# Keys normed and turned once, and brought to the two halves of the partitions by transfers inside SBUF

## The chip, the cores and the metric

One Trainium2 chip, all 8 cores. Each core makes the outputs of 256 of the 2048 prompt rows and of one of the 8 sampled sequences; nothing goes from core to core, so each makes the keys and values of all 2048 rows for itself. The metric is the device time of the slowest core in microseconds (us), as the median of several runs.

## The reference

One layer of a hybrid decoder. h = rms(x) * (1 + scale) + shift is multiplied with one wide matrix, which gives queries, keys, values and gates for two attention branches: a differential one (2 x 4 heads of 64 for the keys, a) and a forgetting one (8 heads of 64, b). What the change is about, the keys:

```
z = h @ w_in
q_a, k_a, v_a, gate_a, q_b, k_b, v_b, f_b, gate_b, m_a, m_b = split(z)
k_a = rms(k_a.reshape(B, T, 2, H_A, DH_A)) * g_k_a
k_b = rms(k_b.reshape(B, T, H_B, DH_B)) * g_k_b
...
s = einsum('bqhd,bkhd->bhqk', q, k) * DH ** -0.5      # then softmax, times v
```

SEQ = 2048, D_MODEL = 1024, 8 key heads of 64 in each branch, all in float32. The normed keys are outputs too.

## The kernel before

**Order.** program() runs own_rows (queries and gates of the core's own rows), then keys_and_values(k, 0), attention_a, keys_and_values(k, 1), attention_b, sample and merge. Each is a block of its own: the next begins when every queue of the last is done. The change touches the two keys_and_values stages. r = 0 is the first stage, r = 1 the second.

**Products in two parts.** Every float32 operand is kept as a rounded part (HI, "high") and the rest (LO, "low"), and a product is the sum of three matmuls (split_product, L199, the matmul at L203).

**A tile.** A stage walks over 16 tiles of 128 rows (j = 0 to 15). In tile j, PE multiplies h (8 slices of 128) with the key columns (keys_product, 24 matmuls of 512 columns), turns the heads of the tile before (Heads.turn, L387), then multiplies with the value columns (values_product: 24 matmuls of 512 columns, in the second stage 48 of 256 and 264). The steps around it:
- SP loads x transposed (load_x, L1283; two rooms, 512 KB in pieces of 512 bytes), in the first stage also the tile's rows (load_row, L870, 512 KB).
- DVE: modulate (L1065) multiplies x by the scale; h_low (L1069) takes the rest. ACT: h_high (L983) rounds; in the first stage row_squares (L975).
- DVE: evict_keys (L345) takes the keys out of PSUM with bias_k, ACT squares them (L350), DVE sums (L359, L361), POOL takes the root (L366), DVE norms (Heads.norm, L379).
- Heads.norm writes every head twice, side by side: 128 x 1024. Heads.turn makes 8 transposes of 128 x 128, one a head, so that the 64 channels of a head come to stand on partitions 0 to 63 and again on 64 to 127. ACT's keys_high (L993) rounds all of it into k.keys; DVE's keys_low (L1102) overwrites partitions 64 to 127 with the rests. k.keys is [128, 8 heads, 2048]: above the rounded part of a head, below its rest.
- evict_values (L1092), values_high (L989) and values_low (L1096) make the values' parts, which SP stores to DRAM.

**DVE's order** in tile j: evict_values(j-1), h_low(j+1), modulate(j+2), evict_keys(j), values_low(j-1), sum, keys_low(j-1), norm. **ACT's**: values_high(j-1), h_high(j+1), row_squares(j+2), square, keys_high(j-1). **PE's**: keys_product(j), turn, values_product(j), and in tiles 3 to 10 of the first stage ada_product for the residual's gate.

**SP's queue.** It waits and issues in the order of the program; a wait holds all that stands behind it. Per tile:

```
load_row(j + 2)                          # first stage; waits for row_squared
load_x(k, sp, r, j + XR)                 # after a wait for h_low, j + 1
raw <- w_ada                             # first stage, tiles 1 to 8; waits for PE's gate_used ("gate load")
stores(j)                                # key rows, value rows (32 KB each), then the values store: 512 KB, waits for v_low
```

Of the kernel before, what the change touches and what calls it, by code (L numbers as in the profile page):

```python
# [16 lines left out]
P = 128  # L17
F32 = mybir.dt.float32
F32R = mybir.dt.float32r
BF16 = mybir.dt.bfloat16  # L20
I32 = mybir.dt.int32
ALU = mybir.AluOpType
# [7 lines left out]
TILES = SEQ // P  # L30
# [34 lines left out]
class Chain:  # L65


    def __init__(self, sem):
        self.sem, self.n = sem, 0
# [231 lines left out]
class Heads:  # L301
# [4 lines left out]

    def __init__(self, k, ctx, tag, sampled, room=None):
        sb, ps, sem = tools(k, ctx, tag)
        self.k, self.sampled = k, sampled
        room = sb("room", [P, 4 * W]) if room is None else room  # L310
        self.z, self.sq = room[:, 0:W], room[:, W:2 * W]
        self.normed = room[:, 2 * W:4 * W].rearrange("p (u c d) -> p u c d", u=U, c=2)
        self.tail_room = sb("tail", [P, W])
        self.tail = self.tail_room[0:NT, :]
        self.ss, self.rstd = sb("ss", [P, U]), sb("rstd", [P, U])
        self.turned_ps = ps("heads_turned", [P, U, P])
        self.S = sems(sem, "done tail_moved joined copied squared summed mean_done rstd_done normed turned high_done low_done gained")
        if room.shape[1] > 4 * W:
            self.out = room[0:RUN, 4 * W:6 * W].rearrange("p (b u d) -> p b u d", b=2, u=U)
# [48 lines left out]
    def norm(self, dve, n, outs_before=None):  # L368
# [7 lines left out]
        if n in self.sampled:  # L376
            ins = self.k.nc.vector.tensor_tensor(self.single(pn).rearrange("p (u d) -> p u d", d=DH), z, r.to_broadcast([pn, U, DH]), ALU.mult)
        else:
            ins = self.k.nc.vector.tensor_tensor(self.normed[:], z.unsqueeze(2).to_broadcast([P, U, 2, DH]),  # L379
                                                 r.unsqueeze(3).to_broadcast([P, U, 2, DH]), ALU.mult)  # L380
# [6 lines left out]
    def turn(self, pe, n):  # L387
        pe.wait_ge(self.S["normed"], n + 1)
        if n:
            pe.wait_ge(self.S["low_done"], n)  # L390
        tr = self.k.nc.tensor.transpose
        if n in self.sampled:
            for p in range(HA):
                last = tr(self.turned_ps[:, p, 0:NT], self.single(NT)[:, p * P:(p + 1) * P], self.k.ident[0:NT, 0:NT])
        else:
            for u in range(U):
                last = tr(self.turned_ps[:, u, :], self.normed[:, u, :, :].rearrange("p c d -> p (c d)"), self.k.ident[:])
        last.then_inc(self.S["turned"], 1)

    def gain_out(self, pool, n, g):  # L400
# [376 lines left out]
def keys_and_values(k, r):  # L777
# [7 lines left out]
    with ExitStack() as ctx:  # L785
# [6 lines left out]
        room = k.w_raw[:].rearrange("p r c -> p (r c)")[:, RAW * WIDTH[1] - 6 * W:RAW * WIDTH[1]]  # L792
        H = Heads(k, ctx, f"kvk{r}", (0,), room)
        H.out_stored = [lasting(k, f"keys{r}{b}") for b in range(2)]
        w = [sb("w_hi", [P, KD, WC], F32R), sb("w_lo", [P, KD, WC], F32R)]
        v_row, v_full = sb("v_row", [P, 2 * W], F32R), sb("v_full", [P, 2, W])
        v_tail = v_full[0:NT, 1, :]
        bias_k, bias_v = sb("bias_k", [P, W]), k.row_room[:, 0:WC - W] if r else sb("bias_v", [P, WC - W])
        choose = v_row[0:PAIR_SHIFT, 0:P].bitcast(F32)
# [43 lines left out]
        def await_low(eng, kt):  # L843
            if kt in POOL_KTS:
                eng.wait_ge(S["w_low_pool"], POOL_KTS.index(kt) + 1)
            else:
# [3 lines left out]
                      "row_in row_squared row_mean row_root modulated h_high h_low v_done v_made v_high v_low vs_done v_tail v_joined v_stored "  # L850
                      "chosen moved spread kept logits_made")
        v_out_stored = [lasting(k, f"values{r}{b}") for b in range(2)]
# [3 lines left out]
        with nc.Block() as block:  # L856
            @block.sync
            def _(sp):
# [13 lines left out]
                def stores(n):  # L872
# [8 lines left out]
                    else:  # L881
                        sp.wait_ge(S["v_joined"], 1)
                        sp.dma_start(v_dst[rows], k.v_s[:, r, :]).then_inc(S["v_s_stored"], 16)

                if r == 0:
                    load_x(k, sp, r, 0)
# [6 lines left out]
                for j in range(TILES):  # L893
# [13 lines left out]
                    if j in GATE_LOAD:  # L907
# [6 lines left out]
                        sp.dma_start(raw[:, kt % GRING, :], t["w_ada"][kt * P:(kt + 1) * P, 2 * D:3 * D]).then_inc(gate_in[kt % GRING], 16)  # L914
                    stores(j)
                sp.wait_ge(S["v_done"], LAST)
                sp.wait_ge(H.S["done"], LAST + 1)
                for n in range(2):
                    load_queries(k, sp, r, n)
                if r:  # L920
# [7 lines left out]
                    sp.dma_start(k.f_parts.rearrange("a h (t p) -> (h t) a p", p=P), f_parts).then_inc(S["rows_stored"], 16)  # L928
                stores(TILES)
                if r:  # L930
                    sp.wait_ge(S["rows_stored"], 16)
                    sp.wait_ge(S["logf_stored"], 32)
# [32 lines left out]
            def _(act):  # L965
# [25 lines left out]
                def keys_high(j):  # L991
                    act.wait_ge(H.S["turned"], j + 2)
                    a.activation(k.keys[:, :, j * P:(j + 1) * P], H.turned_ps[:], ACT.Copy, scale=k.gains[:, G_K[r]:G_K[r] + 1]).then_inc(H.S["high_done"], 1)  # L993

# [59 lines left out]
            def _(dve):  # L1054
# [43 lines left out]
                def keys_low(j):  # L1098

                    dve.wait_ge(H.S["high_done"], j + 1)  # L1100
                    dst = k.keys[DH:P, :, j * P:(j + 1) * P]
                    v.scalar_tensor_tensor(dst, H.turned_ps[DH:P], k.gains[DH:P, G_K[r]:G_K[r] + 1], dst.bitcast(F32),  # L1102
                                           ALU.mult, ALU.subtract).then_inc(H.S["low_done"], 1)
# [1169 lines left out]
```

## Time and profile before

| | |
|---|---|
| median of 3 runs | 957.79 us (957.47 to 989.18) |
| profiled execution, its own time | 961.68 us |
| its span, slowest core (core 3) | 959.9 us |
| spans of the 8 cores | 938.6 to 959.9 us |
| granted TensorE clock, mean per core | 0.915 to 0.925 |
| PE / DVE / ACT / POOL busy | 84% / 58% / 36% / 20% |

The profile is of one execution, taken on every core; unless a group names another, its rows are of core 3. Times in a timeline are us from the start of the span. PE is TensorE's matmuls, PEld its weight loads, DVE VectorE, ACT ScalarE, POOL GpSimd, SPq the queue of SyncE that issues transfers. L with a number is a line of the kernel; a helper's operations all have the helper's line. weights_raw is also the room of the keys' heads (z, sq and normed), kvk_heads_turned the transposes' PSUM, key_x_room the room of x, kv_v_row the values' parts. The first stage lies at about 190 to 428 us, the second at 512 to 742.

### The profile page before, as it was taken

To read this page: it belongs to the slowest core of one execution; us is meant where nothing else is said; L and a number is where in the kernel's file an instruction comes from. 1 tells how busy PE (TensorE), PEld (TensorE's weight loads), DVE (VectorE), ACT (ScalarE), POOL (GpSimd) and SP (SyncE) were. 2 spreads that over 40 slices of the span, in tenths; PEclk is the share of its full clock that TensorE was granted. 3 is DMA by queue.
4 is the path that set the end of the run, shared out by engine and by line. 5 is a ranking of instruction groups with operands and counts; after the bars stand their busy time and mean duration, and the time that the engine had idled before them with its cause. 6 is when DMAs were issued, how large, how long until landed. Compare 5 with 4: busy or idle time off the path is not lost. (4 is left out here: it accounts for less than half of the span.)

```text
span 959.9 us, 11862 instructions; the slowest of 8 cores (938.6 to 959.9 us)
## 1 busy us (share of the span) xinstructions
PE 806.9 (84%) x4541; PEld 656.2 (68%) x4541; DVE 560.8 (58%) x896; ACT 343.6 (36%) x566; POOL 189.4 (20%) x162
## 2 busy tenths in 40 slices
PE   2588788649999999977867999999995688868798
PEld 0155788625877777865656699999984477653498
DVE  0377443035755567648886477666664467764574
ACT  2155444134323233325544322222223266634031
POOL 0122111114422223220003232222221322000200
PEclk9698799968999999997987999999998799978799
DMA  8984498192735655259542033333313555422641
GB/s 260 246 259 98 99 236 179 42 236 73 220 99 173 182 162 159 91 159 232 168 132 86 25 97 96 94 94 94 94 50 122 162 147 155 113 80 111 185 169 46
DMA packets 107629, 132.58 MB, mean 138 GB/s; under 512 B 7032, under 2 KB 82568, under 8 KB 106396
## 3 DMA queue, kind: packets, MB, share of 16 engines
q1 hardware_dynamic: 83764, 113.70, 42.0%
q10 hardware_dynamic: 21248, 10.71, 4.1%
q0 software_dynamic: 2560, 7.41, 2.7%
q8 instruction: 36, 0.59, 0.3%
q14 instruction: 21, 0.17, 0.1%
HBM read 104.23 MB, written 27.57 MB: 137 GB/s over the span
## 5 line engine op out<-in xcount | busy, mean ns | idle before, releaser
L203 PE MATMUL kv_v<-kv_w_hi,key_h_room 128*128 128x512 f32 (+2 forms) x768 | 183.4, 324 | 1.1 <-DVE kv_v_full L1092 1.1
L203 PE MATMUL kv_k<-kv_w_hi,key_h_room 128*128 128x512 f32 x512 | 173.8, 406 | 1.4 <-DVE key_h_room L1069 1.4
L203 PEld LDWEIGHTS kv_v<-kv_w_hi,key_h_room 128*128 128x128 f32 x768 | 129.5, 189 | 12.8 <-issue 1.2
L203 PE MATMUL kv_v<-kv_w_lo,key_h_room 128*128 128x512 f32 (+2 forms) x384 | 123.4, 321 | 0.0
L203 PEld LDWEIGHTS kv_k<-kv_w_hi,key_h_room 128*128 128x128 f32 x512 | 98.7, 193 | 30.5 <-issue 5.5
L366 POOL TENSOR_TENSOR kvk_rstd<-kvk_rstd,keep_neg_half 128x8 f32<-128x8 f32 (+1 forms) x34 | 57.7, 1698 | 250.1 <-DVE kvk_rstd L361 250.1
L203 PE MATMUL kv_k<-kv_w_lo,key_h_room 128*128 128x512 f32 x256 | 103.0, 402 | 0.0
L1069 DVE TENSOR_TENSOR key_h_room<-key_x_room,key_h_room 128x1024 fp32r<-128x1024 f32 x32 | 42.9, 1342 | 64.3 <-ACT key_h_room L983 64.3
L203 PEld LDWEIGHTS kv_v<-kv_w_lo,key_h_room 128*128 128x128 f32 x384 | 72.9, 190 | 5.6
L989 ACT ACTIVATE kv_v_row<-kv_v_full 128x512 fp32r<-128x512 f32 x32 | 20.2, 631 | 156.9 <-DVE kv_v_full L1092 113.4
L203 PE MATMUL own_g<-own_h_hi,own_w_hi 128*128 128x260 f32 x192 | 57.9, 302 | 13.1 <-DVE own_w_lo L552 7.6
L552 DVE TENSOR_TENSOR own_w_lo<-own_raw,own_w_hi 128x512 fp32r<-128x512 f32 x64 | 44.4, 740 | 26.9 <-ACT own_w_hi L547 26.2
L1065 DVE TENSOR_TENSOR key_x_room<-key_x_room,keep_modT 128x1024 f32<-128x1024 f32 x32 | 40.7, 1273 | 29.3 <-DMA key_x_room<-in_xT_keys 28.9
L203 PE MATMUL own_g<-own_h_lo,own_w_hi 128*128 128x260 f32 x192 | 57.1, 297 | 0.0
L203 PE MATMUL own_g<-own_h_hi,own_w_lo 128*128 128x260 f32 x192 | 56.6, 295 | 0.0
L203 PEld LDWEIGHTS kv_k<-kv_w_lo,key_h_room 128*128 128x128 f32 x256 | 49.5, 193 | 10.4
L350 ACT ACTIVATE weights_raw<-weights_raw 128x512 f32<-128x512 f32 x32 | 20.2, 632 | 99.4 <-DVE weights_raw L345 99.4
L408 POOL TENSOR_TENSOR weights_raw<-weights_raw,keep_gain_rows 16x512 f32<-16x512 f32 (+1 forms) x34 | 45.4, 1334 | 48.1 <-DVE weights_raw L379 46.5
L1675 DVE TENSOR_TENSOR attb_p_parts<-attb_t,attb_p_parts 128x512 fp32r<-128x512 f32 x48 | 33.0, 688 | 29.8 <-ACT attb_p_parts L1622 24.8
L203 PEld LDWEIGHTS own_g<-own_h_hi,own_w_hi 128*128 128x128 f32 x192 | 38.8, 202 | 14.4 <-DVE own_w_lo L552 8.6
L1730 PE MATMUL attb_acc<-attb_p_parts,attb_v 128*128 128x256 f32 (+1 forms) x128 | 35.8, 383 | 12.6 <-DVE attb_p_parts L1675 12.2
L1102 DVE SCALAR_TENSOR_TENSOR key_keys<-kvk_heads_turned,keep_gains,key_keys 64x1024 fp32r<-64x1024 f32 x32 | 41.3, 1291 | 7.4 <-ACT key_keys L993 4.4
(311 smaller groups left out, 1658.3 us busy)
## 6 DMA issues: line engine op xcount, KB each, us to landing
own_raw<-in_w_in SPq DMA_DIRECT2D x64, 256.0 KB, 9.5
key_x_room<-in_xT_keys SPq DMA_DIRECT2D x32, 512.0 KB, 6.0
scratch_values<-kv_v_row SPq DMA_DIRECT2D x32, 512.0 KB, 3.1
own_raw<-in_w_ada SPq DMA_DIRECT2D x8, 1024.0 KB, 11.5
key_x_room<-in_x_keys SPq DMA_DIRECT2D x16, 512.0 KB, 6.0
attb_v<-scratch_values ACTq DMA_DIRECT2D x6, 1024.0 KB
weights_raw<-in_w_in SPq DMA_DIRECT2D x8, 516.0 KB, 9.8
weights_raw<-in_w_in SPq DMA_DIRECT2D x8, 512.0 KB, 11.3
```

Of the source, the lines that this page charges most:

```text
L203: ins = k.nc.tensor.matmul(out, left(lp, kt), right(rp, kt), start=first and n == 0, stop=last and n == len(terms) - 1, skip_group_check=True)
L350: self.k.nc.scalar.activation(self.sq[:], self.z[:], ACT.Square).then_inc(self.S["squared"], 1)
L366: self.k.nc.gpsimd.tensor_tensor(self.rstd[0:pn, :], self.rstd[0:pn, :], self.k.neg_half[0:pn, 0:U], ALU.pow).then_inc(self.S["rstd_done"], 1)
L408: self.k.nc.gpsimd.tensor_tensor(self.out[0:rows, n % 2, :, :], rows_in, gain, ALU.mult).then_inc(self.S["gained"], 1)
L552: nc.vector.tensor_tensor(w[c % 2][LO][:, kt, :], raw[:, x % RAW, :], w[c % 2][HI][:, kt, :].bitcast(F32), ALU.subtract).then_inc(S["w_low ...
L989: a.activation(v_part[HI], v_like(j), ACT.Copy).then_inc(S["v_high"], 1)
L1065: v.tensor_tensor(tile, tile, k.modT[:, KD:2 * KD, 0:1].to_broadcast([P, KD, P]), ALU.mult).then_inc(S["modulated"], 1)
L1069: v.tensor_tensor(h[j % 2][LO][:], x[:, j % XR, :, :], h[j % 2][HI][:].bitcast(F32), ALU.subtract).then_inc(S["h_low"], 1)
L1102: v.scalar_tensor_tensor(dst, H.turned_ps[DH:P], k.gains[DH:P, G_K[r]:G_K[r] + 1], dst.bitcast(F32), ALU.mult, ALU.subtract).then_inc(H.S[ ...
L1675: v.tensor_tensor(p_parts[:, n % 2, LO, :], t_ps[:, n % 2, :], p_parts[:, n % 2, HI, :].bitcast(F32), ALU.subtract).then_inc(S["p_low"], 1)
L1730: last = mm(acc[:, h % 2, :, rows], v_parts[h % 2][:, kt, :], p_parts[:, n % 2, :, cols], start=kt == 0, stop=kt == TILES - 1, skip_group_ ...
```

## The change

For the keys' Heads, copies = 1: norm writes every head once (128 x 512), and turn makes 4 transposes of 128 x 128, one for a pair of heads: the even head (0, 2, 4, 6) of a pair comes to stand on partitions 0 to 63, the odd one on 64 to 127. The turned PSUM room of 8 x 128 columns is now two rooms, used in turn, and turn waits for keys_low of the tile but one before. keys_high rounds the 4 pairs (128 x 512) into the places of the even heads in k.keys: for the even head that is the right place, for the odd one it is the wrong half. keys_low writes the rests (128 x 512) into a new room k_lo, after a wait that the transfers of the tile before have landed (k_placed). Three transfers from SBUF to SBUF, 128 KB each in pieces of 512 bytes, put the rest right: the odd heads' rounded part across to partitions 0 to 63 of their own places (the crossing), the odd heads' rests to 64 to 127 of the same places, and, once the crossing has landed, the even heads' rests over what the crossing has read. place_keys issues them in SP's queue, for the tile before, behind the stores of each tile; after the last stores it places the last tile and waits until all have landed. bias_k moves to the room that norm's second copies had.

```diff
-        self.normed = room[:, 2 * W:4 * W].rearrange("p (u c d) -> p u c d", u=U, c=2)
+        self.normed = room[:, 2 * W:(2 + copies) * W].rearrange("p (u c d) -> p u c d", u=U, c=copies)
...
-        self.turned_ps = ps("heads_turned", [P, U, P])
+        self.turned_ps, self.turn_rooms = ps("heads_turned", [P, U, P]), 3 - copies
...
-            ins = self.k.nc.vector.tensor_tensor(self.normed[:], z.unsqueeze(2).to_broadcast([P, U, 2, DH]),
+            ins = self.k.nc.vector.tensor_tensor(self.single(P).rearrange("p (u d) -> p u d", d=DH), z, r.to_broadcast([P, U, DH]), ALU.mult) \
+                if self.copies == 1 else self.k.nc.vector.tensor_tensor(self.normed[:], z.unsqueeze(2).to_broadcast([P, U, 2, DH]),
...
-        if n:
-            pe.wait_ge(self.S["low_done"], n)
+        if n + 1 >= self.turn_rooms + 1:
+            pe.wait_ge(self.S["low_done"], n + 1 - self.turn_rooms)
...
+        elif self.copies == 1:
+            for p in range(HA):
+                last = tr(self.turned(n)[:, p, :], self.single(P)[:, p * P:(p + 1) * P], self.k.ident[:])
...
+    def turned(self, n):
+        return self.turned_ps[:, HA * (n % 2):HA * (n % 2) + HA, :]
...
-        H = Heads(k, ctx, f"kvk{r}", (0,), room)
+        H = Heads(k, ctx, f"kvk{r}", (0,), room, copies=1)
...
+        k_lo, bias_k = sb("k_lo", [P, HA, P], F32R), room[:, 3 * W:4 * W]
...
+                def place_keys(j):
+
+                    cols = slice(j * P, (j + 1) * P)
+                    sp.wait_ge(H.S["high_done"], j + 1)
+                    sp.dma_start(k.keys[0:DH, 1:U:2, cols].bitcast(F32), k.keys[DH:P, 0:U:2, cols].bitcast(F32)).then_inc(S["k_crossed"], 16)
+                    sp.wait_ge(H.S["low_done"], j + 2)
+                    sp.dma_start(k.keys[DH:P, 1:U:2, cols].bitcast(F32), k_lo[DH:P].bitcast(F32)).then_inc(S["k_placed"], 16)
+                    sp.wait_ge(S["k_crossed"], 16 * (j + 1))
+                    sp.dma_start(k.keys[DH:P, 0:U:2, cols].bitcast(F32), k_lo[0:DH].bitcast(F32)).then_inc(S["k_placed"], 16)
...
                     stores(j)
+                    if j:
+                        place_keys(j - 1)
...
                 stores(TILES)
+                place_keys(LAST)
+                sp.wait_ge(S["k_placed"], 32 * TILES)
...
-                    a.activation(k.keys[:, :, j * P:(j + 1) * P], H.turned_ps[:], ACT.Copy, scale=k.gains[:, G_K[r]:G_K[r] + 1]).then_inc(H.S["high_done"], 1)
+                    a.activation(k.keys[:, 0:U:2, j * P:(j + 1) * P], H.turned(j + 1), ACT.Copy, scale=k.gains[:, G_K[r]:G_K[r] + 1]).then_inc(H.S["high_done"], 1)
...
-                    dst = k.keys[DH:P, :, j * P:(j + 1) * P]
-                    v.scalar_tensor_tensor(dst, H.turned_ps[DH:P], k.gains[DH:P, G_K[r]:G_K[r] + 1], dst.bitcast(F32),
+                    if j:
+                        dve.wait_ge(S["k_placed"], 32 * j)
+                    v.scalar_tensor_tensor(k_lo[:], H.turned(j + 1), k.gains[:, G_K[r]:G_K[r] + 1], k.keys[:, 0:U:2, j * P:(j + 1) * P].bitcast(F32),
                                            ALU.mult, ALU.subtract).then_inc(H.S["low_done"], 1)
```

## Rows read from the trace of the kernel before

**Rows 1.** The page, busy us, share of the span and instructions of an engine.

```profile
PE 806.9 (84%) x4541; PEld 656.2 (68%) x4541; DVE 560.8 (58%) x896; ACT 343.6 (36%) x566; POOL 189.4 (20%) x162
```

**Rows 2.** The view of the cores: span and granted clock.

```profile
core 3: 959.9 us, clock 0.915
core 4: 951.8 us, clock 0.923
```

**Rows 3.** Busy time by windows (PE, PEld, DVE, ACT, POOL, clock, DMA share, GB/s).

```profile
560.00:700.00 140.00, 140.00 (x915) 126.89 (x914) 94.60 (x118) 37.58 (x48) 34.27 (x25) 1.00 0.31 92
150.00:160.00 10.00, 7.49 (x61) 7.08 (x59) 2.74 (x5) 3.02 (x7) 1.08 (x2) 1.00 1.04 215
```

**Rows 4.** Timeline of one tile of stage two: start, us, engine, line, operation.

```profile
612.81 1.03 PEld L397 LDWEIGHTS kvk_heads_turned<-keep_ident,weights_raw 128*128 128x128 f32 x8
613.24 0.75 DVE L345 SCALAR_TENSOR_TENSOR weights_raw<-kv_k,keep_roots,kv_bias_k 128x512 f32<-128x512 f32 x1 [0.68 <-PE kv_k L203]
...
614.57 1.10 ACT L993 ACTIVATE key_keys<-kvk_heads_turned,keep_gains 128x1024 fp32r<-128x1024 f32 x1
614.62 0.34 SPq L880 DMA_DIRECT2D scratch_values<-kv_v_row  x1
...
615.01 0.43 SPq L1283 DMA_DIRECT2D key_x_room<-in_xT_keys  x1
...
623.53 1.22 DVE L1065 TENSOR_TENSOR key_x_room<-key_x_room,keep_modT 128x1024 f32<-128x1024 f32 x1
...
625.01 1.03 PEld L397 LDWEIGHTS kvk_heads_turned<-keep_ident,weights_raw 128*128 128x128 f32 x8
```

**Rows 5.** DMA view, median us to landing: stage two (cores 3, 6, 4), then stage one's quiet tiles.

```profile
scratch_values<-kv_v_row SPq DMA_DIRECT2D x12, 512.0 KB, 3.1
key_x_room<-in_xT_keys SPq DMA_DIRECT2D x11, 512.0 KB, 5.0
...
scratch_values<-kv_v_row SPq DMA_DIRECT2D x12, 512.0 KB, 3.8
key_x_room<-in_xT_keys SPq DMA_DIRECT2D x11, 512.0 KB, 5.7
...
key_x_room<-in_xT_keys SPq DMA_DIRECT2D x11, 512.0 KB, 6.9
...
key_x_room<-in_xT_keys SPq DMA_DIRECT2D x3, 512.0 KB, 6.2
...
scratch_values<-kv_v_row SPq DMA_DIRECT2D x2, 512.0 KB, 3.3
key_x_room<-in_xT_keys SPq DMA_DIRECT2D x2, 512.0 KB, 6.9
```

**Rows 6.** Timeline of stage one: evict_keys in two gate tiles and in two quiet ones.

```profile
309.72 0.75 DVE L345 SCALAR_TENSOR_TENSOR weights_raw<-kv_k,keep_roots,kv_bias_k 128x512 f32<-128x512 f32 x1
...
322.64 0.75 DVE L345 SCALAR_TENSOR_TENSOR weights_raw<-kv_k,keep_roots,kv_bias_k 128x512 f32<-128x512 f32 x1
...
368.24 0.75 DVE L345 SCALAR_TENSOR_TENSOR weights_raw<-kv_k,keep_roots,kv_bias_k 128x512 f32<-128x512 f32 x1
...
380.30 0.75 DVE L345 SCALAR_TENSOR_TENSOR weights_raw<-kv_k,keep_roots,kv_bias_k 128x512 f32<-128x512 f32 x1 [0.83 <-issue]
```

**Rows 7.** DMA view: 237 to 245 us, then stage one's value rows from 240 to 360.

```profile
key_x_room<-in_xT_keys SPq DMA_DIRECT2D x1, 512.0 KB, 6.8
...
out_v_a<-kv_v_full SPq DMA_DIRECT2D x10, 32.0 KB, 5.4
```

**Rows 8.** DMA view, with little in the queue: 548 to 556 us and 737 to 745.

```profile
key_x_room<-in_xT_keys SPq DMA_DIRECT2D x1, 512.0 KB, 4.1
...
scratch_f_parts<-weights_raw SPq DMA_DIRECT2D x1, 192.0 KB, 2.1
```

**Rows 9.** Timeline: the last values store of stage one, the first of attention_a.

```profile
425.41 0.34 SPq L880 DMA_DIRECT2D scratch_values<-kv_v_row  x1
...
428.89 0.39 SPq L1360 DMA_DIRECT2D atta_v_hi<-scratch_values  x1
```

More of the change, by code:

```diff
@@ L301, with __init__ @@
 class Heads:
-    def __init__(self, k, ctx, tag, sampled, room=None):
+    def __init__(self, k, ctx, tag, sampled, room=None, copies=2):
         sb, ps, sem = tools(k, ctx, tag)
-        self.k, self.sampled = k, sampled
+        self.k, self.sampled, self.copies = k, sampled, copies
         room = sb("room", [P, 4 * W]) if room is None else room
         self.z, self.sq = room[:, 0:W], room[:, W:2 * W]
-        self.normed = room[:, 2 * W:4 * W].rearrange("p (u c d) -> p u c d", u=U, c=2)
+        self.normed = room[:, 2 * W:(2 + copies) * W].rearrange("p (u c d) -> p u c d", u=U, c=copies)
         self.tail_room = sb("tail", [P, W])
@@ L797, in keys_and_values @@
         v_tail = v_full[0:NT, 1, :]
-        bias_k, bias_v = sb("bias_k", [P, W]), k.row_room[:, 0:WC - W] if r else sb("bias_v", [P, WC - W])
+        k_lo, bias_k = sb("k_lo", [P, HA, P], F32R), room[:, 3 * W:4 * W]
+        bias_v = k.row_room[:, 0:WC - W] if r else sb("bias_v", [P, WC - W])
         choose = v_row[0:PAIR_SHIFT, 0:P].bitcast(F32)
@@ L850, in keys_and_values @@
                       "row_in row_squared row_mean row_root modulated h_high h_low v_done v_made v_high v_low vs_done v_tail v_joined v_stored "
-                      "chosen moved spread kept logits_made")
+                      "k_crossed k_placed chosen moved spread kept logits_made")
         v_out_stored = [lasting(k, f"values{r}{b}") for b in range(2)]
```

## The prediction, made before the changed kernel was run

> **What bounds the kernel now.** I read the page first, then the cores, the busy windows, the timeline of one tile, and the DMA view. The page says that PE is busy for 84% of the span [rows 1]. The change touches only the two stages that make keys and values, so the question is what ends a tile there. In 140 us of the second of them PE is busy for all 140 us at a granted clock of 1.00 [rows 3]. A tile lasts 12.20 us, from the eight transposes of the heads at 612.81 to those at 625.01 [rows 4]. DVE (94.60 of 140 us) and ACT (37.58) have room [rows 3]. In the first stage a tile lasts 12.92 us while ada_product runs in it and 12.06 us after that [rows 6]. So both stages are bound by PE, and what leaves PE there leaves the span, as long as nothing else becomes longer than PE's tile.
>
> What could: the x load of tile j+2. It leaves SP at 615.01, after the values store at 614.62 [rows 4], and lands 5.0 us later [rows 5], at 620.0. DVE modulates that tile only at 623.53 [rows 4]. So 3.5 us are to spare in each tile. The slowest core is core 3 with 959.9 us; core 4 has 951.8 [rows 2]. Core 4's die has slower transfers: there the x load lands after 5.7 us on core 6 and 6.9 on core 4, and the values store after 3.8 instead of 3.1 [rows 5].
>
> **What goes.** Eight transposes take 1.03 us [rows 4]; four take half, so PE loses 0.51 us a tile, 32 tiles: 16.4 us if PE stays the bound. DVE's norm, keys_low and ACT's keys_high get half the elements per partition. I take 0.75 us for keys_low, from evict_keys, the 512-wide operation of the same kind out of PSUM [rows 4], and about 0.6 for keys_high (half of its 1.10, with a little over). All of that lies beside PE's products, so by itself it is worth nothing inside a tile; only in the second stage's tail, where the norm stands in a chain from DVE to SP, do I count 0.5 us. The second room for turned heads is worth nothing either: it only shortens a wait of PE, and PE has no idle time here [rows 3]. The move of bias_k costs nothing, it is only another address. DVE's new wait for k_placed is for transfers sent a tile earlier; they land about 8 us before it, and behind it would stand norm and everything for the next tile.
>
> **What comes.** Three transfers of 128 KB per tile, and three new waits in SP's queue, ahead of the next tile's row load, x load, gate load and stores: for high_done, for low_done, and for k_crossed, the landing of the first transfer. The first two are nearly met when SP arrives. The third is a full round trip of a DMA, and the next x load stands behind it. This makes a loop: x load lands, modulate, evict_keys, values_low, values store, crossing, its landing, third transfer, x load of the next tile. PE is not in it. Its length, from evict_keys to evict_keys:
> - evict_keys to the values store: 614.62 - 613.24 = 1.38 us [rows 4].
> - The store's landing V: 3.1 us on core 3, 3.8 on core 6 [rows 5].
> - The crossing is issued at about 2.0 us (keys_high starts at 1.33, takes 0.6), behind the store's 512 KB in the same queue. No transfer between two places of SBUF is in this trace. Alone, 192 KB in pieces of 512 bytes landed in 2.1 us [rows 8], so I estimate 1.8 for 128 KB. But a small store behind a large load lands late: 32 KB took 5.4 us behind the gate load [rows 7]. I take 0.15 us after the store's landing. Bounds: at 3.8 us if the store doesn't hold it (0.85 less on core 3, 1.5 less on core 6), and 1.0 more if reading and writing the same memory is slow.
> - SP sees it and issues the third transfer: 0.05 + 0.40.
> - The x load. Today it has the values store ahead of it; then it has one or two of the 128 KB transfers. With nearly nothing ahead it landed in 4.1 us [rows 8], today in X = 5.0. I take X - 0.4 (bounds: 4.1, and core 4's 6.9).
> - From landing to evict_keys, modulate with the hand-over: 1.2.
>
> Sum: V + X + 2.8. In the second stage this is 3.1 + 5.0 + 2.8 = 10.9 us on core 3, less than PE's new 11.7: there the gain of 0.5 stands. With core 6's numbers it is 3.8 + 5.7 + 2.8 = 12.3: 0.1 more than today.
>
> In the first stage the row load goes ahead of the x load, 0.45 more. In its quiet tiles X is 6.2 on core 3 and 6.9 (V 3.3) on core 6 [rows 5]: 12.6 and 13.5 us, against 12.06. In the gate tiles the gate load now runs ahead of the stores, since SP waits for PE's gate_used. Once the loop is longer than PE's tile, that wait is long met and the gate load follows the x load. When the three loads went out together in that order X was 6.8 [rows 7]; nothing is taken off it: V + X + 3.65 = 13.6 and, with V of 3.8, 14.3, against 12.92.
>
> The x load stands behind a placing for j = 2 to 13, 12 tiles a stage; in the first, 7 have the gate and 5 are quiet. The other 8 tiles of both stages gain 0.5 each: -4.1.
>
> At each stage's end the third transfer must land before the block closes. Today the values store leaves at 425.41 and the next stage starts at 428.89 [rows 9], 0.4 after the landing. Then: crossing 0.15 later, and a third transfer of 1.8: 2.0 us a stage, +4.0 (bounds 0 and 8). The second stage's end has the same order.
>
> The sum, core 3: 12 x (-0.5) + 5 x 0.5 + 7 x 0.65 - 4.1 - 0.5 + 4.0 = +0.5, a span of 960.4. Core 4, given the latencies of core 6, the middle of its die: 12 x 0.1 + 5 x 1.4 + 7 x 1.35 - 4.1 - 0.5 + 4.0 = +17.1, 951.8 + 17.1 = 968.9. Core 4 becomes the slowest. The profiled execution took 961.7 us for a span of 959.9, 1.8 around it, and the median of the runs is 957.8, 3.9 less. So 968.9 + 1.8 - 3.9 = 966.8; I forecast **967 us**.
>
> Two rules of the Trainium skill bear on it. "DMA: Bandwidth & Descriptors", in its section on the anatomy of one DMA, puts one transfer at 2.0 us plus its bytes over 436 GB/s, 2.3 us for 128 KB; [rows 8] with 2.1 us for 192 KB is below that, and by the page each stage's end would be an estimated 0.5 us later, 968 in all. The same page, on queues, rings and completion order, says that the semaphore increment lands only after every earlier write of that DMA engine. That speaks against this change: the crossing would be reported only after the values store, and the bound without holding, on which the first rival rests, falls away. The trace has no pair on the path of this change; [rows 7] agree with it.
>
> **The rivals.**
> First, PE stays the bound: the crossing isn't held by the store, and x loads land in 4 to 5 us because their queue is empty. For it: core 3's loop in the second stage is already below PE's tile, and four of eight cores have such latencies. Against it: the first stage, with two or three loads a tile. Price: 32 x -0.51 - 0.5 + 2 to 4 = -13 to -15 on core 3: **943 to 945**, faster, but by less than 2%. It decides where V + X stays below 8.9 in stage two and 8.3 in stage one.
> Second, on the other side, the x loads of the slow die don't speed up: on core 4 X is 6.9 in stage two. V + X + 2.8 = 13.5, +1.3 x 12 = 16; and if stage one's loads there are slower by the same 1.2, its tiles are 14.7 and 15.5, +2.6 x 12 = 31; with -0.6 of the rest: +46, **996 us**. For it: that is what core 4 shows now. Against it: a core that waits shifts in time against its neighbours, and may get out of their way. It decides from about half a microsecond a tile above my sum.
> Third, the clock falls. PE would wait 1 to 2 us a tile. If half of 12 tiles' 11.2 us ran at 1.2 instead of 2.4 GHz it would cost up to 12 x 5.6 = 67 less the waits: over **1000**. Against it: in a stretch where PE was busy for only 7.49 of 10 us the granted clock was still 1.00 [rows 3].
> Fourth, the change doesn't do what it says for the time: the loop comes out at PE's old tile, gain and wait cancel, and the two ends leave **958 to 962**. It is the near edge of my forecast and counted in it.
>
> **Chances.** The forecast, 955 to 978: 0.58. First rival 0.17, second 0.20, third 0.05. The range for 8 in 10 goes from 945 to 992; low because of the first rival, high because of most of the second. Faster by over 2% (about what a measurement of this kernel can tell from no change), below 938.6, would need more than all that leaves PE: 0.04. Slower by over 2%, above 976.9: the second and third rival and a tenth of the forecast's: 0.31. Within 2%: 0.65.
>
> **What would show it.** Right: transposes 128 instead of 256 in the two stages; PE no longer busy throughout in stage one, its weight loads waiting for key_h_room; DVE's modulate waiting for the x load in most tiles of stage one, on die 1 most; tiles of 13 to 14 us there and 11.7 to 12.3 in stage two; the crossing's landing just behind the values store's; SP's x load 4 us later after evict_keys than now. Wrong: no waits for x loads and tiles of 11.6 to 12.4 everywhere (first rival); a crossing that takes more than 4 us; a clock below 1.00 between 240 and 720 us (third).

## The result and the profile after

The changed kernel takes 962.68 us (median of 20 runs), the kernel before beside it on the same chip 958.06. The ratio is 1.0049, 95% interval 1.0029 to 1.0069: some 4.6 us slower, little, but more than nothing. The forecast was 967 with a range of 945 to 992. Some executions of any of these kernels run in a slower state, one die at a lower granted clock; all ratios here compare the others alone, and the means for e3 and e9 below leave out cores 6 and 7, which the profiled execution caught in that state.

The page after, busy us of each engine [rows 1]:

```profile
PE 790.3 (82%) x4413; PEld 639.7 (66%) x4413; DVE 522.3 (54%) x896; ACT 331.1 (34%) x566; POOL 187.5 (19%) x162
```

PE has 128 instructions and 16.6 us less. The work left PE as planned, and the kernel is slower. Core 4 was forecast to become the slowest; it is 3.3 us below core 3 [rows 2]:

```profile
core 3: 962.5 us, clock 0.911
core 4: 959.2 us, clock 0.914
```

Busy time by windows on core 3: stage two, as in [rows 3], a stretch of stage one, and the same stretch in the kernel before (PE, PEld, DVE, ACT, POOL, clock, DMA share, GB/s):

```profile
560.00:700.00 140.00, 140.00 (x908) 126.75 (x908) 82.49 (x121) 33.59 (x48) 37.39 (x26) 1.00 0.45 131
262.00:410.00 148.00, 140.68 (x653) 107.40 (x654) 75.54 (x115) 44.92 (x68) 40.06 (x36) 0.99 0.61 176
...
262.00:410.00 148.00, 148.00 (x726) 116.34 (x725) 93.19 (x119) 50.04 (x70) 41.12 (x36) 1.00 0.49 148
```

Stage two is still bound by PE. In stage one PE now stands still for 7.3 of 148 us; before, it was busy for all 148. So the two stages part ways. Times between fixed points of each core, mean of the eight cores of one profiled execution (worked out from the starts of DVE's key evictions, 16 a stage, and of each attention stage's first DVE operation):

```
                                        before   after   difference
stage one, 1st to 16th key eviction      182.1   185.1      +3.0
16th eviction to attention_a              14.3    20.0      +5.7
attention_a to stage two's first x        83.7    83.0      -0.7
from there to the first eviction          31.7    31.4      -0.3
stage two, 1st to 16th key eviction      184.7   177.9      -6.8
16th eviction to attention_b              11.95   14.6      +2.65
```

The sum is +3.4 (without rounding) of the 4.6. Stage two gives 6.8; stage one takes 3.0 where it should give the same; the two ends take 8.3, and that of stage one, the second line, is the largest loss of all.

One tile of stage two, core 3, DVE and then SP's queue, from eviction to eviction [rows 4]:

```profile
621.29 0.74 DVE L345 SCALAR_TENSOR_TENSOR weights_raw<-kv_k,keep_roots,weights_raw 128x512 f32<-128x512 f32 x1
...
631.13 1.23 DVE L1087 TENSOR_TENSOR key_x_room<-key_x_room,keep_modT 128x1024 f32<-128x1024 f32 x1 [1.39 <-DMA key_x_room<-in_xT_keys]
632.27 0.74 DVE L345 SCALAR_TENSOR_TENSOR weights_raw<-kv_k,keep_roots,weights_raw 128x512 f32<-128x512 f32 x1
...
622.66 0.34 SPq L888 DMA_DIRECT2D scratch_values<-kv_v_row  x1
623.30 0.60 SPq L897 DMA_DIRECT2D key_keys<-key_keys  x1
624.31 0.60 SPq L899 DMA_DIRECT2D key_keys<-kv_k_lo  x1
626.12 0.59 SPq L901 DMA_DIRECT2D key_keys<-kv_k_lo  x1
626.75 0.59 SPq L1306 DMA_DIRECT2D key_x_room<-in_xT_keys  x1
```

That is the predicted loop: the third transfer at 626.12 leaves when the crossing of 623.30 has landed, the x load behind it, and DVE waits for that load. Evictions are 10.98 us apart here, less than PE's tile, which is 11.74 (transposes at 617.82, 629.56 and 641.30 on this core). This is one of the shorter turns of the loop: over the 12 evictions of the stage that have a placing ahead of their x load the median is 11.3 and the range 10.9 to 12.3. DVE's wait is in slack. In stage one the same loop is longer. Core 3, a gate tile, the same lines:

```profile
310.34 0.74 DVE L345 SCALAR_TENSOR_TENSOR weights_raw<-kv_k,keep_roots,weights_raw 128x512 f32<-128x512 f32 x1
...
321.89 1.23 DVE L1087 TENSOR_TENSOR key_x_room<-key_x_room,keep_modT 128x1024 f32<-128x1024 f32 x1 [3.17 <-DMA key_x_room<-in_xT_keys]
323.04 0.74 DVE L345 SCALAR_TENSOR_TENSOR weights_raw<-kv_k,keep_roots,weights_raw 128x512 f32<-128x512 f32 x1
...
312.35 0.60 SPq L897 DMA_DIRECT2D key_keys<-key_keys  x1
313.36 0.60 SPq L899 DMA_DIRECT2D key_keys<-kv_k_lo  x1
315.18 0.59 SPq L901 DMA_DIRECT2D key_keys<-kv_k_lo  x1
315.81 0.60 SPq L878 DMA_DIRECT2D key_x_room<-in_x_keys  x1
316.45 0.44 SPq L1306 DMA_DIRECT2D key_x_room<-in_xT_keys  x1
```

12.70 us: the row load goes ahead of the x load, and the two land later than one. PE could do such a tile in 12.4 and a quiet one in 11.6 (the transposes of e1 below are that far apart), and it waits. Over the 12 evictions with a placing ahead the loop takes 13.2 us a tile on this core. PE's wait is not for x itself. It stands in turn, for the norm of the tile before:

```profile
315.19 0.66 PE L398 MATMUL kvk_heads_turned<-keep_ident,weights_raw 128*128 128x128 f32 x4 [0.77 <-DVE weights_raw L379]
```

Six such waits between 250 and 412 us add up to 7.2 us. DVE works in its own order: modulate, with its wait for the x load, stands ahead of evict_keys, and the sum, the root and the norm follow that. So a late x load makes the norm of an older tile late. Whether another order on DVE would cut this tie is not tested here.

The end of stage one on core 3, SP's queue [rows 9]:

```profile
424.68 0.59 SPq L901 DMA_DIRECT2D key_keys<-kv_k_lo  x1
425.37 1.26 SPq L1316 DMA_DIRECT2D key_h_room<-scratch_q_kept  x2
...
428.20 0.60 SPq L897 DMA_DIRECT2D key_keys<-key_keys  x1
428.84 1.36 SPq L899 DMA_DIRECT2D key_keys<-kv_k_lo  x1
434.29 0.59 SPq L901 DMA_DIRECT2D key_keys<-kv_k_lo  x1
437.16 0.39 SPq L1383 DMA_DIRECT2D atta_v_hi<-scratch_values  x1
```

The last crossing leaves at 428.20 and the third transfer behind it only at 434.29: a landing of 6.1 us, behind two query loads of 512 KB from 425.37 and the last values store; inside the stage only the values store stands ahead of a crossing. Before, those loads went out at 413.77, ahead of all that.

Last, the DMA view of stage two, cores 3, 4 and 6 in turn [rows 5]:

```profile
key_x_room<-in_xT_keys SPq DMA_DIRECT2D x12, 512.0 KB, 4.5
key_keys<-kv_k_lo SPq DMA_DIRECT2D x24, 128.0 KB, 2.5
key_keys<-key_keys SPq DMA_DIRECT2D x12, 128.0 KB, 2.8
...
key_x_room<-in_xT_keys SPq DMA_DIRECT2D x12, 512.0 KB, 4.5
...
key_x_room<-in_xT_keys SPq DMA_DIRECT2D x12, 512.0 KB, 4.6
```

The 6.9 and 5.7 us of cores 4 and 6 are gone.

### The profile page after: what moved, and what is told of

Read it like the earlier page. It is cut to its first block and busy times, and to the rows that moved or that the text cites. A ratio compares the mean times of both kernels' runs of the same rounds, so it can differ in the third digit from the quotient of the medians.

```text
span 962.5 us, 11730 instructions; the slowest of 8 cores (946.5 to 962.5 us)
## 1 busy us (share of the span) xinstructions
PE 790.3 (82%) x4413; PEld 639.7 (66%) x4413; DVE 522.3 (54%) x896; ACT 331.1 (34%) x566; POOL 187.5 (19%) x162
## 5 line engine op out<-in xcount | busy, mean ns | idle before, releaser
L203 PE MATMUL own_g<-own_h_hi,own_w_hi 128*128 128x260 f32 x192 | 58.1, 303 | 11.3 <-DVE own_w_lo L559 6.8
L1753 PE MATMUL attb_acc<-attb_p_parts,attb_v 128*128 128x256 f32 (+1 forms) x128 | 34.8, 374 | 12.6 <-DVE attb_p_parts L1698 11.7
L554 ACT ACTIVATE own_w_hi<-own_raw 128x512 fp32r<-128x512 f32 x64 | 36.6, 631 | 19.3 <-DMA own_raw<-in_w_in 16.0
```

Source lines behind the costliest of these rows:

```text
L203: ins = k.nc.tensor.matmul(out, left(lp, kt), right(rp, kt), start=first and n == 0, stop=last and n == len(terms) - 1, skip_group_check=True)
L554: nc.scalar.activation(w[c % 2][HI][:, kt, :], raw[:, x % RAW, :], ACT.Copy).then_inc(S["w_high"], 1)
L1753: last = mm(acc[:, h % 2, :, rows], v_parts[h % 2][:, kt, :], p_parts[:, n % 2, :, cols], start=kt == 0, stop=kt == TILES - 1, skip_group_ ...
```

## The experiments

The theory, T1: the round trip of the crossing stands in SP's queue ahead of the x load and eats PE's gain in stage one; at the ends the same waits take more. The rivals: T2, the bytes and the issues of the transfers are what costs; T3, the chain evict, square, root, norm, turn is late for PE by itself. The table gives, for each run, the four segments above that move (means of eight cores, of six for e3 and e9) and the ratio to the kernel before beside it.

```
                    stage one  end one  stage two  end two   ratio, interval
before                182.1     14.3     184.7      11.95    1
after                 185.1     20.0     177.9      14.6     1.0049 (1.0029 to 1.0069)
e1 no transfers       175.5     13.7     177.9      11.6     0.9853 (0.9809 to 0.9896)
e2b late placing      176.5     17.9     177.9      14.6     0.9943 (0.9918 to 0.9967)
e3 no round trip      177.7     17.1     178.0      13.5     0.9914 (0.9884 to 0.9943)
e4 queries first      184.0     19.2     178.1      14.6     1.0017 (0.9996 to 1.0038)
e5 before, x later    182.0     14.5     184.7      11.9     0.9994 (0.9968 to 1.0019)
e6 before + trip      188.9     16.7     184.5      12.0     1.012  (1.009 to 1.015)
e9 before + bytes     182.6     15.8     184.7      12.1     1.0002 (0.998 to 1.0023)
e7 short ends         176.2     16.7     177.9      13.4     0.9891 (0.9864 to 0.9917)
e8 ScalarE's queue    176.4     19.3     178.0      13.5     0.9939 (0.9918 to 0.9961)
```

### e1: no transfers

```diff
-                    if j:
-                        place_keys(j - 1)
...
-                place_keys(LAST)
-                sp.wait_ge(S["k_placed"], 32 * TILES)
...
-                    a.activation(k.keys[:, 0:U:2, j * P:(j + 1) * P], H.turned(j + 1), ACT.Copy, ...
+                    a.activation(k.keys[:, :, j * P:(j + 1) * P].rearrange("p (u c) t -> p u c t", c=2), H.turned(j + 1).unsqueeze(2).to_broadcast([P, HA, 2, P]), ACT.Copy, ...
...
-                    if j:
-                        dve.wait_ge(S["k_placed"], 32 * j)
```

> The kernel after with none of the three transfers between the partitions: SyncE issues none of them and waits for none, and ScalarE writes each turned block to the even and to the odd place in one instruction, as many elements as before the change. Left out: the rests of the keys are in k_lo alone and never reach k.keys, and both places hold rounded parts of the same half. The four transposes a tile stay. Theory T1 (the transfers and their place in SyncE's order eat what TensorE gains): 942 to 945 us, that is 14 to 16 below before and 18 to 20 below after; keys' evictions 11.74 us apart in both stages. Rival T3 (stage one is slow because the norm's path VectorE, GpSimd, VectorE, TensorE is late by itself): stage one stays at 12.3 us and more a tile, the time stays above 950.

Measured: 14 us under before (0.9853), stage one at 175.5 us, 11.7 a tile. PE on core 3, a window of stage one:

```profile
262.00:400.00 138.00, 138.00 (x656) 107.34 (x655) 75.85 (x117) 47.08 (x65) 39.97 (x35) 1.00 0.53 159
```

PE is busy throughout. So halving the transposes is worth 0.45 us a tile in both stages (6.6 and 6.8 us over 15 tiles), and the norm's path is not late by itself, only behind DVE's wait for x: T3 falls.

### e2: the same transfers behind the x load

```diff
                         load_x(k, sp, r, j + XR)
+                    if j > 1:
+                        place_keys(j - 2)
...
                     stores(j)
-                    if j:
-                        place_keys(j - 1)
...
                     load_queries(k, sp, r, n)
+                if r == 0:
+                    place_keys(LAST - 1)
```

(In the second stage the last but one placing goes behind the dist load.)

> All of the work and all three transfers, but SyncE places the keys of tile j-2 behind the x load of iteration j in place of the keys of tile j-1 behind the stores of iteration j, and the query loads go ahead of the last but one placement. So no x load and no query load stands behind the crossing's landing. T1 (the place in the queue): 943 to 948 us, stage one at about 11.8 us a tile. Rival T2 (the bytes of the transfers beside the x loads are what costs): stays within 3 us of after where only the queries' part is won (957 to 960), with x landings no shorter and tiles of 12.3 us and more in stage one. Danger: VectorE's keys_low of a tile waits for the placement of the tile ahead, which now comes some 4 us later; if that binds, its rows show a wait for k_placed.

Measured: 0.9967, interval 0.9908 to 1.0026; stage one 176.8 us. The interval leaves it open whether that is a gain, so it ran again beside e7:

> The kernel of e2_late_place once more, beside e7 on the same chip, since its ratio of 0.9967 had an interval of 0.9908 to 1.0026. By its segments (stage one 176.8 us in place of 182.1 before, stage two 177.9 in place of 184.7, the two ends 3.5 and 2.7 us longer) it should stand 6 us under before: ratio 0.992 to 0.996.

Measured 0.9943 (0.9918 to 0.9967), stage one 176.5. All the work and all three transfers are there, and stage one is within 1 us of the kernel without any. One tile of it on core 3, SP's queue:

```profile
306.41 0.45 SPq L878 DMA_DIRECT2D key_x_room<-in_x_keys  x1
306.90 0.88 SPq L1309 DMA_DIRECT2D key_x_room<-in_xT_keys  x1
307.83 1.37 SPq L897 DMA_DIRECT2D key_keys<-key_keys  x1
309.24 0.64 SPq L899 DMA_DIRECT2D key_keys<-kv_k_lo  x1
315.17 0.59 SPq L901 DMA_DIRECT2D key_keys<-kv_k_lo  x1
```

The crossing behind two loads of 512 KB now takes 7.3 us, more than twice what it took, and on this core PE's tiles are those of e1, 12.4 and 11.6 us, because no x load waits behind the crossing. That is against T2: it is the place in the queue. The expected 943 to 948 was too low (e2 and e2b measured 950.5) by the two ends, which this kernel keeps at 17.9 and 14.6 us.

### e3: the third transfer doesn't wait for the crossing

```diff
-                    sp.wait_ge(S["k_crossed"], 16 * (j + 1))
-                    sp.dma_start(k.keys[DH:P, 0:U:2, cols].bitcast(F32), k_lo[0:DH].bitcast(F32)).then_inc(S["k_placed"], 16)
+                    if j:
+                        sp.wait_ge(S["k_crossed"], 16 * j)
+                    other = slice(cols.start - P, cols.stop - P) if j else slice(LAST * P, TILES * P)
+                    sp.dma_start(k.keys[DH:P, 0:U:2, other].bitcast(F32), k_lo[0:DH].bitcast(F32)).then_inc(S["k_placed"], 16)
```

> The kernel after with the same three transfers of the same bytes at the same point of the queue, but the third goes to the columns of the tile ahead, so that it needn't wait for this tile's crossing to land (it waits for the crossing of the tile ahead, long landed). Left out: the rests of the even heads end up under the wrong tile. It takes the landing of 2.7 us (2.8 to 3.4 in stage one) out of SyncE's order ahead of each x load. T1: stage one's tiles come down by 0.3 to 0.5 us of 12.3 to 14.8 at the least, some 4 to 10 us in all: 952 to 958. T2 (bytes) and T3 (norm path): no change beyond 1 us from after (962).

Measured 0.9914 and 177.7 us: 7.4 of the 9.6 us that e1 wins in stage one over after come back when nothing but this wait is gone. The other 2.2 are what is left for the bytes, the issues and the two short waits ahead of the x load. At the end of stage one 2.9 of the 5.7 us come back. The expectation had the direction and undersized it (952 to 958 against a ratio of 0.9914, 947 at before's 955.6 on that chip).

### e6 and e9: the round trip alone, put into the kernel before

e6 adds one transfer of 128 KB behind the stores and a wait for it; e9 is e6 with the wait only at the stage's end.

```diff
                     stores(j)
+                    if j:
+                        cols = slice((j - 1) * P, j * P)
+                        sp.wait_ge(H.S["low_done"], j + 1)
+                        sp.dma_start(k.keys[DH:P, 1:U:2, cols].bitcast(F32), k.keys[0:DH, 1:U:2, cols].bitcast(F32)).then_inc(S["k_crossed"], 16)
+                        sp.wait_ge(S["k_crossed"], 16 * j)
```

> The kernel before with one 128 KB transfer from partitions to partitions behind the stores of each iteration from the second on, and SyncE's wait for its landing, so that the x load behind it goes a round trip later; the eight transposes of before stay. The transfer writes over rests of the odd heads (their values are lost; the work isn't less). T1 (what costs in the change is the round trip in SyncE's queue ahead of the x loads): stage one, whose tiles take 12.15 us by TensorE alone, goes up by 1 to 6 us in all and its x loads (7.7 us before) land sooner, near 5.4; stage two keeps its 184.6 us; the whole 957 to 965. Rival (the round trip hides wholly behind TensorE where the tile is 12.25 us long): stage one keeps 181.3 to 182.8 us on every core and the time is that of before.

> The kernel before with the same 128 KB transfer behind each iteration's stores as in e6_before_round_trip, but SyncE doesn't wait for its landing (one wait at the stage's end in place of fifteen); the rests of the odd heads are overwritten as there. e6 took stage one from 182.1 to 188.9 us. T1 (the wait in SyncE's queue is the cost): stage one within 182 to 184 us, ratio to before 1.000 to 1.003. T2 (the transfer itself, its 0.6 us of issue and its bytes in the queue): stage one near 187 to 189 and a ratio of 1.01.

Measured: with the wait 1.012 and stage one 6.8 us longer; without it 1.0002 and 0.5 us longer. Inside the loop the bytes of one such transfer cost next to nothing, the wait does not; it cost a little more than the 1 to 6 us expected. At the end of stage one the transfer alone adds 1.5 us and with the wait 2.4. Stage two, with its larger slack, shows neither. One tile of e6 in stage one, core 0:

```profile
332.06 0.74 DVE L345 SCALAR_TENSOR_TENSOR weights_raw<-kv_k,keep_roots,kv_bias_k 128x512 f32<-128x512 f32 x1
...
333.43 0.34 SPq L880 DMA_DIRECT2D scratch_values<-kv_v_row  x1
335.83 0.60 SPq L919 DMA_DIRECT2D key_keys<-key_keys  x1
338.28 0.36 SPq L870 DMA_DIRECT2D key_x_room<-in_x_keys  x1
338.69 0.43 SPq L1288 DMA_DIRECT2D key_x_room<-in_xT_keys  x1
...
346.23 0.75 DVE L345 SCALAR_TENSOR_TENSOR weights_raw<-kv_k,keep_roots,kv_bias_k 128x512 f32<-128x512 f32 x1
```

14.17 us for this tile, one of the longer ones. Over the 12 evictions that stand behind the transfer the mean is 13.4 us, against 13.1 in the changed kernel, though there is one transfer and not three: this one waits for the rests of eight blocks, 1.29 us of DVE behind 1.10 of ACT, and leaves 2.40 us after the values store, where the changed kernel's crossing waits for the rounded parts of four blocks alone and leaves 0.64 after. So the halved work of ACT and DVE, which the prediction counted at nothing, may have been worth something on this loop; no run separates it from what the transfer waits for.

### e5: why the slow x loads went away

```diff
                 for j in range(TILES):
+                    if j > 1:
+                        sp.wait_ge(H.S["low_done"], j)
```

> The kernel before with one wait more: the x load of an iteration (and the row load ahead of it in stage one) is issued only when the low parts of the keys of the tile two back are written, about 2 us later than it could go. Nothing else changes. It asks why xT loads landed in 6.9 and 5.7 us on cores 4 and 6 in the trace of before and in 4.5 everywhere in the trace of after. Theory A (order in the queue: a load that starts beside the stores of its own tile is slower): stage two's median falls from 5.0 or more to 4.3 to 4.7 on all cores, stage two stays TensorE-bound (12.25 us a tile), the time is 956 to 962. Theory B (the 6.9 of core 4 belonged to that one execution): the median may be 5.0 or any other number, with no link to the wait. E1, where the x load's place is that of before, already showed 4.9 on core 4.

Measured: time unchanged (0.9994), stage two's x loads on cores 0 and 4:

```profile
key_x_room<-in_xT_keys SPq DMA_DIRECT2D x10, 512.0 KB, 4.1
...
key_x_room<-in_xT_keys SPq DMA_DIRECT2D x10, 512.0 KB, 4.1
```

and 4.1 to 4.4 on all eight cores, against 5.0 to 6.9 [rows 5]. e1, whose x loads leave right behind the stores as before, has 5.0 on core 3, and on core 4:

```profile
key_x_room<-in_xT_keys SPq DMA_DIRECT2D x9, 512.0 KB, 4.9
```

Both theories hold in part. An x load that is issued 2.4 us behind the values store in place of 0.4 lands 0.6 to 0.9 us sooner after its issue; that is order. What core 4 had beyond 5.0 was not there in e1 with the same order: that part belonged to one execution, or to the chip it ran on, and not to core 4 as such. In that execution the values stores of all four cores of die 1 were slow, too (3.8 to 4.0 us, in e1 3.1 to 3.2 on all eight cores).

### e4, e7 and e8: the ends

e4 moves only the query loads ahead of the last but one placing.

> The kernel after with one thing moved: in the last iteration of a stage the two query loads are issued ahead of the placement of the last but one tile's keys. T1: stage one's end gets back what the load's slip from 413.77 to 425.37 cost, 4 to 5 us, and stage two's end 0 to 2: 956 to 959. Rival (the end waits only for the last tile's crossing and third transfer, whoever is queued ahead of it): no change beyond 1 us from after.

This expectation missed: the end came down by 0.8 us (20.0 to 19.2), not 4 to 5; stage one's 184.0 in place of 185.1 is of the size in which executions differ. Core 1, the end of stage one:

```profile
408.19 1.08 SPq L1319 DMA_DIRECT2D key_h_room<-scratch_q_kept  x2
411.05 0.60 SPq L897 DMA_DIRECT2D key_keys<-key_keys  x1
...
417.63 0.59 SPq L901 DMA_DIRECT2D key_keys<-kv_k_lo  x1
...
420.56 0.75 DVE L1128 SCALAR_TENSOR_TENSOR kv_k_lo<-kvk_heads_turned,keep_gains,key_keys 128x512 fp32r<-128x512 f32 x1 [3.35 <-DMA key_keys<-kv_k_lo]
```

The loads now delay the crossing of the last but one tile (6.6 us) in place of the last one's (6.1), and a wait that had cost nothing so far passes it on: keys_low of the last tile waits 3.35 us for k_placed, since k_lo has one room. The delay is only handed over. So e7, built on e2, takes both waits out: the last tile's parts go into rooms that are free by then, and the last but one crossing goes ahead of the query loads.

```diff
+                if r == 0:
+                    place_keys(LAST - 1, (0, 1))
                 sp.wait_ge(S["v_done"], LAST)
...
+                    high, low = (heads_of(H.z), heads_of(H.sq)) if j == LAST else (k.keys[:, 0:U:2, cols].bitcast(F32), k_lo[:].bitcast(F32))
...
+                        if j < LAST:
+                            sp.wait_ge(S["k_crossed"], 16 * (j + 1))
...
-                    if j:
+                    if 0 < j < LAST:
                         dve.wait_ge(S["k_placed"], 32 * j)
```

> All of the work. The kernel of e2_late_place with the ends of the two stages shortened: for the last tile ScalarE writes the rounded parts into the room of the unnormed keys and VectorE the rests into the room of the squares (both free by then), so that VectorE doesn't wait for the placement of the tile ahead and the third transfer doesn't wait for the crossing; ScalarE copies the even heads' rounded parts to their place; and in stage one the last but one tile's crossing and second transfer go ahead of the query loads. T1: the gap from the last eviction of keys to attention comes down from 17.9 to 15 or so (stage one) and from 14.6 to 12.5 or so (stage two), 4 to 5 us in all: ratio to before 0.987 to 0.991. Rival (the values' store and the query loads end last anyway): less than 2 us from e2_late_place.

Measured 0.9891 (0.9864 to 0.9917), ends of 16.7 and 13.4 us: 1.2 less than e2b at each, half of what was expected. On core 0 the last transfer of stage one leaves at 415.96 and the next stage starts at 420.29, 4.3 us later, with the values store and the query loads ahead of it. Is it their place in the queue?

```diff
-                for n in range(2):
-                    load_queries(k, sp, r, n)
...
+                def queries_in(act):
+                    act.wait_ge(S["v_done"], LAST)
+                    act.wait_ge(H.S["done"], LAST + 1)
+                    for n in range(2):
+                        load_queries(k, act, r, n)
```

> All of the work. The kernel of e7_late_place_short_ends with the two query loads of 512 KB issued by ScalarE, on its own queue, in place of SyncE. In e4 the crossing issued behind them at 411.05 let the third transfer start only at 417.63, 6.6 us later; elsewhere a crossing lands in 2.7. Theory Q (order within one queue): with the loads on another queue the last transfers of stage one land in 3 us or so in place of 4.3 (415.96 to 420.28), and the gap from the last eviction of keys to attention falls from 16.7 to 15.5 or so; ratio to before 0.986 to 0.989. Rival (the queues share the same DMA engines, so the bytes delay the transfers from either queue): the gap stays at 16.3 to 17, the ratio that of e7 (0.989), or worse by what ScalarE's two issues (1 us) cost.

Measured 0.9939: worse than e7, the end at 19.3 us, above what either theory allowed. Core 0, ScalarE's queue and then SP's:

```profile
409.17 0.84 ACTq L1338 DMA_DIRECT2D key_h_room<-scratch_q_kept  x2
...
410.34 0.60 SPq L900 DMA_DIRECT2D key_keys<-key_keys  x1
411.35 0.60 SPq L903 DMA_DIRECT2D key_keys<-kv_k_lo  x1
418.14 0.59 SPq L907 DMA_DIRECT2D key_keys<-kv_k_lo  x1
```

The crossing is alone in its queue but for the values store, and takes 7.8 us, 1.2 us behind 1 MB that went out by another queue. Theory Q falls: another queue doesn't shelter a small transfer from a large one ahead of it in time. e7 sends the same crossing 1.7 us ahead of the loads, and there the third transfer can leave 2.8 us after it:

```profile
407.86 0.60 SPq L900 DMA_DIRECT2D key_keys<-key_keys  x1
...
409.56 1.03 SPq L1334 DMA_DIRECT2D key_h_room<-scratch_q_kept  x2
410.70 0.60 SPq L907 DMA_DIRECT2D key_keys<-kv_k_lo  x1
```

## Why the prediction came out as it did

The number fell inside the range and the likeliest case was the right one (within 2%), but partly by errors that cancel. Step by step:

**What leaves PE.** Sized nearly right. 0.51 us a tile and 16.4 in all were forecast; e1 shows 0.45 a tile (PE's tiles go from 12.83 to 12.39, 12.08 to 11.63 and 12.19 to 11.74) and 14 us for the whole.

**The loop.** The mechanism was right, and named as the cause of the loss: e3, e6 and e9 show that it is the wait, not the bytes. Stage two on core 3: 10.9 forecast, a median of 11.3 measured, with PE's tile above it. The terms of that sum: the values store landed in 2.8 (3.1 taken), the crossing about 0.6 after it (0.15), each transfer's issue took 0.60 (0.40). The crossing took 2.8 us from its issue, or 2.4 in e6, where it leaves later; my 1.8 for 128 KB was too low. The Trainium skill's figure ("DMA: Bandwidth & Descriptors", anatomy of one DMA), an estimated 2.3, was nearer, though the page fitted it to transfers issued by GpSimd and these are issued by SyncE. One sign was wrong: PE's weight loads were to wait for key_h_room, and they wait for the norm, behind DVE's wait for x.

**Stage one.** Core 3 was to lose 5.0 us (7 gate tiles at 0.65, 5 quiet ones at 0.5, less 4 times 0.5); it lost 3.7 (182.4 to 186.1). The loop itself was sized well: 13.6 and 12.6 us were forecast, 13.2 on average over those 12 tiles, and 13.2 is what they took. The loss came out near by luck. The same 12 evictions took 12.2 us a tile before, not the 12.92 and 12.06 that the sum started from, so they lost 11.7 us and not 7; and the other three gave back 8.0 us and not 1.5 to 2, because evictions that had fallen behind PE caught up once no x load stood ahead of them (the last two are 8.31 and 8.50 us apart, less than PE's tile). How far DVE may fall behind PE before PE waits is a slack that the sum didn't have.

**The slow die: the step that failed.** "Core 4, given the latencies of core 6, the middle of its die", gave it +14.4 us in stage one and -0.9 in stage two, +17.1 in all, and this made the forecast of 967. Measured: +4.1 and -6.8 (184.65 to 177.86), and its span rose by 7.4. In stage two its x loads took 4.5 us, not 5.7 less 0.4. A median of one execution was taken as a property of the die (e1: 4.9 on core 4 in place of 6.9 and 4.8 on core 6 in place of 5.7, with the order unchanged), and the later start of the load in the changed queue takes off more than the 0.4 (e5: 4.1 to 4.4). The second rival, 996, rested on the same reading and falls with it.

**The ends: a mis-sized term.** 2.0 us a stage were forecast, 4.0 in all, less 0.5 for DVE's shorter work; measured +5.7 and +2.65, just past the upper bound of 8. What was missed in stage one is that SP's new waits also hold load_queries, which then run into the last crossing; what stands behind the new waits was counted for the x load and the gate load, not for the loads behind the loop. That is a part: the wait for the crossing accounts for 2.9 of the 5.7 us and 1.1 of the 2.65 (e3), and moving the query loads alone gives back 0.8 (e4). And DVE's wait for k_placed, "for transfers sent a tile earlier", costs nothing inside the stages, but not at their ends (0.16 us in the changed kernel, 3.35 in e4).

**The rivals.** The first, PE stays the bound, came true in stage two and not in stage one; e2b is the kernel in which it holds in both, with all the transfers, and it gains 5.5 us and not 13 to 15, since the two ends take 6.3 where the price has 2 to 4, and the transposes give less than 16.4. The clock hardly fell: 1.00 in stage two, 0.99 in stage one, where on core 3 it went down to 0.83 between 340 and 350 us, behind PE's longest wait of 2.15 us. What the change gives and what it takes nearly cancel, as the fourth rival said, but in different stages and not tile by tile.

**The balance.** +5.0 - 8.1 + 3.5 = about +0.5 on core 3 was forecast; its segments measure +3.7 - 6.7 + 8.8 = +5.8; its span rose by 2.6, mostly since its first eviction came 1.6 us earlier (234.4 to 232.8) and its attention_a took 1.1 less. The mean over the cores is +3.4. Had core 3's own sum been the forecast, it would have been 958, 4 us too low; with core 4's it was 4 too high.

What stays open: what the larger part of stage one's end (5.7 us) is made of beyond the crossing's wait, where the last 3 us of it in e7 (16.7 us against e1's 13.7) could be saved, and how long the third transfer of e7 would take without the values store ahead of it.

## What to carry to other kernels

A wait for a transfer's landing, put into the queue that also issues the loads, delays every load behind it by that round trip. First ask what stands behind it, then put the wait behind the load that the next tile needs: here the same three transfers, one step later in the queue and with the ends untied, turn a loss of 0.5% into a gain of 1.1%. At a stage's end look again: loads for the next stage and single rooms that are free of cost inside the loop sit on the path there, and a load moved ahead of a transfer can simply hand the delay on. A load that comes late can also hold an engine that never touches it, through the order of the engine between them: here PE waited for a norm. And do not take the latencies of one die in one execution for its own.

## What the hardware did that I had not expected

- A transfer of 128 KB between two places of SBUF takes 2.4 to 2.8 us from issue to landing, and 0.60 us of the issuing queue, where a 512 KB x load alone in its stretch took 4.1 [rows 8].
- Behind 1 MB of loads the same transfer takes 6.1 to 7.8 us, through the same queue (the changed kernel's end, e2b, e4) or with the loads in another (e8).
- A load of 512 KB issued 2.4 us after a store of 512 KB landed in 4.1 us, issued 0.4 us behind it in 5.0 (e5, [rows 5]).
